# Low parts of the output weight's second half moved from GpSimd to VectorE, and a new order of the engines behind key tile 7

### Which function is being tuned?

```python
h = rms_norm(x, norm_gain)
proj = jnp.einsum('bsd,de->bse', h, w_in)            # 1024 -> q,k,v,gate of A and B, forget
qa, ka, va, ga, qb, kb, vb, gb, fb = jnp.split(proj, SPLITS, axis=-1)
qa, ka, qb, kb = rms_norm of each head (64 wide) with a gain
ya = window_attention(qa, ka, va, sinks, rel_bias_table)     # two chunks of 64 keys
log_f = jax.nn.log_sigmoid(fb + b_forget)
# forgetting attention, 8 heads: causal softmax of q.k/8 + c_t - c_s, c = cumsum(log_f)
yb = forgetting_attention(qb, kb, vb, log_f)
y = jnp.concatenate([ya * silu(ga), yb * silu(gb)], axis=-1)
x = x + jnp.einsum('bse,ed->bsd', y, w_out)
```

### Which lines change?

The four subtractions that make the low parts of WO1 leave GpSimd and go to VectorE, in `split_out_lo`, at three places. On TensorE the scores of units 2 and 3 leave key tile 7 for the gate projection GB (ahead of its k = 4, together with the turning of K7), the turning of K6 goes to k = 2, and the low units' turns, their scores of units 4 and 5 and the first two weighings go to k = 6 of GB. Behind that, the four gate turns alternate with output parts 0 to 3, and the remaining high units come behind them. ScalarE and VectorE are put in a matching order.

```diff
--- before.py
+++ after.py
@@ -449,12 +449,6 @@
 
             mask_c(6)
             mask_c(7)
-            for pair in range(4):
-                ks = slice(2 * pair, 2 * pair + 2)
-                pool.wait_ge(s_whi, split_no("WO1", pair))
-                nc.gpsimd.tensor_tensor(w_lo[0][:, ks, :], w_raw[:, ks, :], f32(w_hi[0][:, ks, :]),
-                                        ALU.subtract).then_inc(s_wolo[1], 1)
-
         @block.scalar
         def _(act):
             def split_v_hi(k):
@@ -711,39 +705,39 @@
 
             split_hi("WO0", range(3))
             square("K7")
-            store_turned("K6")
             split_hi("WO0", [3])
             root("K7")
+            store_turned("K6")
             nc.scalar.activation(warm, x_r[:, 0:1], ACT.Exp)
             exp_scores(0)
+            store_turned("K7")
             exp_scores(1)
             exp_scores(2)
-            store_turned("K7")
             store_probs(0)
             exp_scores(3)
-            store_y_hi(0)
             split_hi("WO1", [0])
             store_probs(1)
             split_hi("WO1", [1])
             exp_scores(4)
             store_probs(2)
             store_probs(3)
+            store_y_hi(0)
             exp_scores(5)
             store_probs(4)
             split_hi("WO1", [2])
             tanh(1, "GB", sig_b)
+            store_probs(5)
             exp_scores(6)
             exp_scores(7)
-            store_probs(5)
             split_hi("WO1", [3])
             store_gate_T(1)
-            store_probs(6)
+            store_gate_T(2)
             store_y_hi(1)
-            store_gate_T(2)
-            store_probs(7)
-            store_y_hi(2)
             store_gate_T(3)
             store_gate_T(4)
+            store_y_hi(2)
+            store_probs(6)
+            store_probs(7)
             store_y_hi(3)
             store_y_hi(4)
 
@@ -829,7 +823,7 @@
                     ks, s = slice(2 * pair, 2 * pair + 2), SLOT[chunk]
                     dve.wait_ge(s_whi, split_no(chunk, pair))
                     nc.vector.tensor_tensor(w_lo[s][:, ks, :], w_raw[:, ks, :], f32(w_hi[s][:, ks, :]),
-                                            ALU.subtract).then_inc(s_wolo[0], 1)
+                                            ALU.subtract).then_inc(s_wolo[int(chunk[2])], 1)
 
             def sum_squares(name):
                 g = groups(name)
@@ -1066,32 +1060,34 @@
                 dve.wait_ge(s_O, m + 1)
                 nc.vector.tensor_tensor(y_T[:, p, :], pv_T(p), gate_T[:, p, :], ALU.mult).then_inc(s_y, 1)
 
-            split_out_lo("WO0", [0])
-            bias_scores(2)
-            split_out_lo("WO0", [1])
-            bias_scores(3)
-            split_out_lo("WO0", [2])
+            split_out_lo("WO0", range(3))
             sum_squares("K7")
             split_out_lo("WO0", [3])
             scaled("K7")
-            for m in range(NP):
+            bias_scores(2)
+            scale_gate(0)
+            bias_scores(3)
+            for m in range(1, NP):
                 scale_gate(m)
-            store_y_lo(0)
             bias_scores(4)
             bias_scores(5)
+            split_out_lo("WO1", range(2))
+            store_y_lo(0)
             store_probs(4)
             bias_scores(6)
             bias_scores(7)
-            store_probs(5)
             set_gates(1, "GB", gate_b)
             for m in range(NP, NH):
                 scale_gate(m)
             store_weighed(4)
+            split_out_lo("WO1", [2])
+            store_y_lo(1)
+            store_probs(5)
+            split_out_lo("WO1", [3])
+            store_weighed(5)
             store_probs(6)
-            store_y_lo(1)
-            store_weighed(5)
+            store_y_lo(2)
             store_probs(7)
-            store_y_lo(2)
             store_weighed(6)
             store_y_lo(3)
             store_weighed(7)
@@ -1128,13 +1124,13 @@
                 if name is not None:
                     mm.then_inc(s_proj, 1)
 
-            def keys(t, between=()):
+            def keys(t):
                 if t < 2:
                     pe.wait_ge(s_va, t + 5)
                     pe.wait_ge(s_xms, 2 * t + 1)
                 else:
                     pe.wait_ge(s_kn, normed_no(f"K{t - 2}"))
-                project(f"K{t}", "K", ps[:, t % 2, :], hT_hi[:, t], hT_lo[:, t], t == 0, t == NT - 1, between)
+                project(f"K{t}", "K", ps[:, t % 2, :], hT_hi[:, t], hT_lo[:, t], t == 0, t == NT - 1)
 
             def own(name, between=()):
                 project(name, name, ps[:, BANK[name], :], rev_hi, rev_lo, True, True, between)
@@ -1380,42 +1376,40 @@
                     if k == NK - 1:
                         mm.then_inc(s_o, 1)
 
-            def turn_K7_and_first_probs():
+            def middle_scores():
+                scores(2)
                 turn_normed("K7")
+
+            def low_units():
                 turn_probs(0)
+                scores(4)
+                turn_probs(1)
+                weigh(0)
+                turn_probs(2)
+                turn_probs(3)
+                weigh(1)
 
             scores(0)
-            keys(7, {4: lambda: scores(2)})
-            turn_normed("K6")
-            own("GB", {6: turn_K7_and_first_probs})
-            scores(4)
-            turn_probs(1)
-            weigh(0)
-            turn_probs(2)
-            weigh(1)
-            turn_probs(3)
+            keys(7)
+            own("GB", {2: lambda: turn_normed("K6"), 4: middle_scores, 6: low_units})
+            weigh(2)
+            turn_probs(4)
             scores(6)
-            turn_probs(4)
-            weigh(2)
+            turn_probs(5)
             weigh(3)
-            turn_probs(5)
             weigh(4)
-            out_part(0)
-            out_part(1)
-            turn_gate(1)
+            for p in range(NP):
+                out_part(p)
+                turn_gate(p + 1)
+            weigh(5)
             turn_probs(6)
-            out_part(2)
-            weigh(5)
-            turn_gate(2)
+            out_part(4)
             turn_probs(7)
-            out_part(3)
-            turn_gate(3)
             weigh(6)
-            turn_gate(4)
-            out_part(4)
+            out_part(5)
             weigh(7)
-            for k in range(5, NK):
-                out_part(k)
+            out_part(6)
+            out_part(7)
 
 
 def bucket_one_hot():
```

### Where does the old version spend its time?

One profiled execution on the slowest core, in us unless ns is written; L12 is line 12 of the kernel. 1 busy time (PEld: TensorE's weight loads), 2 busy tenths in 40 slices (PEclk: granted clock), 3 DMA queues, 4 the chain that ended last, 5 costly groups with the idle time before them and its releaser, 6 DMA issues.

```text
span 177.4 us, 3264 instructions; the slowest of 8 cores (175.6 to 177.4 us)
## 1 busy us (share of the span) xinstructions
PE 166.8 (94%) x1250; PEld 143.7 (81%) x1250; DVE 118.0 (66%) x223; ACT 108.2 (61%) x196; POOL 36.6 (21%) x29
## 2 busy tenths in 40 slices
PE   7469999999999999999999999999999999997990
PEld 7469999899999889888878888887866855786880
DVE  0258548989979962795887884995169844796122
ACT  3359579950096748644779799575055999973100
POOL 2820000009900000100000010645024009550000
PEclk9999999999999999999999999999999999999999
DMA  4899999991005267019458973399940770400003
GB/s 74 146 316 263 205 306 266 315 351 75 4 4 171 66 220 257 0 57 344 135 190 268 243 260 145 138 242 320 267 130 4 224 240 9 122 0 4 0 4 120
DMA packets 12591, 28.84 MB, mean 163 GB/s; under 512 B 1336, under 2 KB 4128, under 8 KB 11296
## 3 DMA queue, kind: packets, MB, share of 16 engines
q1 hardware_dynamic: 12576, 28.64, 54.0%
HBM read 28.07 MB, written 0.56 MB: 161 GB/s over the span
## 4 chain that ended last, share of the span: by engine, by line
PE 84%; DMA 5%; DVE 3%; issue 3%; SPq 1%; ACT 0%; DVEq 0%
PE ps L1163 25%; PE ps L1112 15%; PE ps L1114 15%; PE ps L1113 15%; PE ps L1108 5%; DMA vf_raw<-w_vf_in 5%; PE ps L1304 3%; PE ps L1366 3%; PE ps L1257 1%; PE ps L1176 1%; PE ps L1336 1%; DVE prob_high L1022 1%; DVE small L1052 1%; DVE w_raw L1103 1%; PE ps L1280 1%
## 5 line engine op out<-in xcount | busy, mean ns | idle before, releaser
L496 ACT CAST w_hi<-w_raw 128x1024 fp32r<-128x1024 f32 (+1 forms) x32 | 30.9, 992 | 15.9 <-DVE x_sq L818 9.1
L1163 PE MATMUL ps<-vf_hi,hT_hi 128*128 128x256 f32 (+1 forms) x128 | 35.5, 285 | 3.7 <-ACT vf_hi L462 2.3
L1163 PE MATMUL ps<-vf_lo,hT_hi 128*128 128x256 f32 (+1 forms) x128 | 35.2, 283 | 0.4 <-DVE vf_lo L876 0.4
L1163 PE MATMUL ps<-vf_hi,hT_lo 128*128 128x256 f32 (+1 forms) x128 | 35.2, 283 | 0.0
L824 DVE TENSOR_TENSOR w_lo<-w_raw,w_hi 128x1024 fp32r<-128x1024 f32 (+1 forms) x24 | 27.9, 1203 | 7.4 <-ACT w_hi L496 7.4
L1163 PEld LDWEIGHTS ps<-vf_hi,hT_hi 128*128 128x128 f32 x128 | 23.7, 188 | 4.3 <-ACT vf_hi L462 2.5
L1112 PE MATMUL ps<-w_hi,hT_hi 128*128 128x512 f32 x64 | 25.8, 403 | 0.0
L1114 PE MATMUL ps<-w_hi,hT_lo 128*128 128x512 f32 x64 | 25.0, 391 | 0.0
L1113 PE MATMUL ps<-w_lo,hT_hi 128*128 128x512 f32 x64 | 25.0, 390 | 0.0
L1163 PEld LDWEIGHTS ps<-vf_lo,hT_hi 128*128 128x128 f32 x128 | 23.7, 188 | 0.6 <-DVE vf_lo L876 0.6
L1163 PEld LDWEIGHTS ps<-vf_hi,hT_lo 128*128 128x128 f32 x128 | 23.7, 188 | 0.0
(11 more groups left out here) (161 smaller groups left out, 325.8 us busy)
## 6 DMA issues: line engine op xcount, KB each, us to landing
w_raw<-w_main_in SPq DMA_DIRECT2D x10, 1024.0 KB, 6.8
w_raw<-w_out_in SPq DMA_DIRECT2D x4, 1024.0 KB, 9.0
xs<-xT_in SPq DMA_DIRECT2D x15, 256.0 KB, 8.9
vf_raw<-w_vf_in SPq DMA_DIRECT2D x8, 260.0 KB, 8.5
h_spare<-c_rows_dram SPq DMA_DIRECT2D x8, 256.0 KB, 10.7
kv_raw<-xqT_in SPq DMA_DIRECT2D x2, 512.0 KB, 13.3
w_raw<-w_sm_in SPq DMA_DIRECT2D x2, 512.0 KB, 4.6
h_spare<-c_rows_dram SPq DMA_DIRECT2D x8, 128.0 KB, 8.7
```

The source lines that it names most:

```text
L496: nc.scalar.copy(w_hi[SLOT[chunk]][:, ks, 0:c], w_raw[:, ks, 0:c]).then_inc(s_whi, 1)
L1163: mm = nc.tensor.matmul(dst, (hT_hi, hT_hi, hT_lo)[term][:, t, k, :], (vf_hi, vf_lo, vf_hi)[term][:, k, cols_v], start=(k == 0 and term == ...
```

### How fast was the old version?

| what | before |
|---|---|
| time, median of 3 runs | 178.97 us (178.75 to 179.24) |
| the profiled execution | 179.15 us, span 177.4 us on its slowest core, 175.6 to 177.4 us on all |
| TensorE matmul busy | 166.8 us, 94% |
| VectorE busy | 118.0 us, 66% |
| ScalarE busy | 108.2 us, 61% |
| GpSimd busy | 36.6 us, 21% |
| granted TensorE clock, mean of the slowest core | 1.000 of full speed |
| low part of a pair of weight tiles, VectorE, 128x1024 | 1203 ns each, the mean of 24 |
| low part of a pair of output weight tiles, GpSimd, 128x1024 | 2382 ns each, four of them |
| high part of such a pair, ScalarE | 992 ns each, the mean of 32 |
| share of the chain of waits | TensorE 84%, DMA 5%, VectorE 3%, issue 3% |

### Did it help?

Faster: a run takes 0.57% less time than it did.

The changed kernel took 178.45 us against 179.3 us for the kernel before, medians of 20 runs each, which lie 0.85 us apart. The ratio on record, which is not the quotient of these two medians, is 0.9943, 95% interval 0.9925 to 0.9961: faster by 1.0 us, with the interval from 0.7 to 1.3 us.

The account below looks back on a forecast made before the run. Behind key tile 7 TensorE was taken to bound the kernel, almost without a gap from 128 us to near 173 us. Terms -0.4 - 0.9 + 0.2 + 0.2 = -0.9 us gave 178.0 us, range 177.1 to 179.2 us.

Parts of the forecast that it names:

- the cause named for the larger part: Behind key tile 7: GpSimd's weight splitting stretched one VectorE gate scaling to 2.16 us instead of 0.35, delaying everything behind it 1.8 us.
- the 1.3 us that the prediction called the most that could be won: TensorE from 128 to near 173 us: only two waits, 0.9 and 0.4 us, its matmuls staying the same.
- The 0.4 us wait for the last score bias: TensorE's wait for VectorE: probabilities copy done before the scores, bias about 0.5 us ahead of need, gaining 0.4 us.
- The 0.9 us wait: TensorE's wait for VectorE's weighing product of unit 4: should go without GpSimd's work, gaining 0.9 us.
- The 0.2 us for two more changes between projection and transposes: TensorE, gate projection: two added changes between projection matmuls and small transposes cost 0.1 us each, 0.2 us in all.
- The 0.2 us for the gate copy on ScalarE: Second turned gate waits for its cast and copy behind the last exponential on full ScalarE: perhaps 0.2 us lost.
- VectorE's room for 4.9 us more: VectorE's four added low parts, 1.2 us each, should fit its idle time before 151.7 us and behind 161 us.
- The feared loss: Gate projection: three or four late turns of low units' probabilities cost TensorE 2 us, giving 180.2 us; slower: chance 0.13.

### Why was the prediction right, and which of its terms were not?

**The outcome.** Forecast were 178.0 us, about 1 us less than the kernel before (a sum of 0.9 us); measured were 178.45 us, a ratio of 0.9943 (0.9925 to 0.9961), which is 1.0 us less. Direction and size were right, and the cause named for the larger part was right. That the number fits so closely is in part luck: of the sum's terms, a gain of 0.4 us came out at 0.16 us, two costs of 0.2 us each did not appear, and TensorE's own timeline became 1.44 us shorter, more than the 1.3 us that the prediction called the most that could be won. Of these 1.44 us the time shows 1.0 us.

**The main cause: one GpSimd instruction that held up one VectorE instruction.** In the kernel before, GpSimd's fourth subtraction for the output weight ran from 157.58 us for 2.38 us; VectorE's scaling of the gate for pair 2 started at 157.96 us and ended at 160.12 us, 0.16 us behind it, in 2.16 us where its neighbours take 0.35 us. TensorE's next weighing, which needs VectorE's product behind that scaling, started at 161.23 us:

```profile
157.58 2.38 POOL L455 TENSOR_TENSOR w_lo<-w_raw,w_hi 128x1024 fp32r<-128x1024 f32 x1 [1.90 <-ACT w_hi L496]
```
```profile
160.06 0.28 PE L1114 MATMUL ps<-w_hi,yT_lo 128*128 128x256 f32 x1
161.23 1.15 PE L1366 MATMUL ps<-pT_high,v_b 128*64 128x64 f32 x32 [0.90 <-DVE h_spare L1067]
```

The prediction took this as the reason why TensorE waited 0.9 us for the product of unit 4, and that was right. With the old order kept and only the four low parts moved to VectorE, the kernel took 0.994 of the time (0.990 to 0.998), the scaling took 0.35 us, and the stretch from the first output product to TensorE's last matmul fell from 18.09 to 17.10 us. With the old order and GpSimd's fourth subtraction cut to an eighth of its columns, and nothing given to VectorE, that stretch was 17.09 us and the ratio 0.991 (0.989 to 0.994). With the new order but the low parts left on GpSimd, a scaling took 2.29 us again, the stretch was 17.66 us against the changed kernel's 16.81 us, and the ratio was 0.998 (0.996 to 1.001). So the move away from GpSimd is worth 0.85 to 0.99 us of the 1.44 us that TensorE's timeline gained, and the order alone, with the low parts on GpSimd, 0.57 us, a gain too small to be told from none in that run's time (the two together give a little less than their sum). In the time nothing of the order's gain is to be seen: the changed kernel's ratio is no lower than that of either variant with the old order (three runs each).

The Trainium skill, "SBUF — State Buffer", section "Who interferes with whom", says that a VectorE instruction with two SBUF inputs contends with a GpSimd instruction that reads SBUF, and that the shared ports are an exclusive lock. The traces agree: the scaling has both inputs in SBUF and ended 0.16 us behind GpSimd's subtraction both times, while a score bias, which has one input in PSUM, took 1.23 us at 153.58 us beside GpSimd's third subtraction (153.29 us, 2.39 us), as long as without it (1.22 us at 152.33 us).

**The 0.4 us wait for the last score bias: the step that failed.** The prediction said that VectorE's copy of turned probabilities would be out of the way, so that the bias would end 0.5 us ahead of need and the wait would go. The copy was out of the way, but the new order also puts the turn of unit 4 and the weighing of unit 2 ahead of the scores of units 6 and 7. The bias of unit 6 then waited 1.15 us for those scores and started at 152.35 us, where it had started at 152.33 us (22.91 us behind the first scores of the stage, where it had been 22.97 us); TensorE's wait went from 0.40 to 0.27 us, and the stretch from the first scores to the first output product became 0.16 us shorter (25.51 to 25.35 us), not 0.4 us. With the weighing of unit 2 moved behind those scores, one line, the wait was gone and that stretch was 25.06 us. The prediction had the copy right and put the scores too early: it did not count that the new order holds them back behind that turn and that weighing.

**The 0.9 us wait: right, and a little larger.** Taking it away shortened the stretch behind the first output product by 0.99 us. By the starts, the weighing came 1.17 us behind the last narrow output product (160.06 to 161.23 us); with the low parts on VectorE and the old order it came 0.21 us behind it (159.88 to 160.09 us). The difference is 0.96 us. The listed idle time of 0.9 us counts from a modelled end, so starts are the better measure.

**The 0.2 us for two more changes between projection and transposes: wrong in sign.** With GpSimd out of the way in both, the new order's stretch from the first output product to the last matmul is 0.29 us shorter than the old order's (16.81 against 17.10 us), and neither has a wait inside it. So the new order saves there instead of costing, and this is what took the gain beyond the two waits. In the changed kernel an output part with a gate turn ahead of the next is 1.51 us from start to start (156.33 to 157.84 us):

```profile
156.33 0.48 PE L1108 MATMUL ps<-w_hi,yT_hi 128*128 128x512 f32 x1
...
157.82 0.27 PE L1104 MATMUL ps<-ident,gate_b 128*128 128x128 f32 x1
157.84 0.48 PE L1108 MATMUL ps<-w_hi,yT_hi 128*128 128x512 f32 x1
...
159.33 0.27 PE L1104 MATMUL ps<-ident,gate_b 128*128 128x128 f32 x1
159.36 0.48 PE L1108 MATMUL ps<-w_hi,yT_hi 128*128 128x512 f32 x1
```

Two output parts with nothing between them were 1.41 us apart in the kernel before (170.27 to 171.68 us), so a single turn between two parts costs 0.10 us in all. Three of the four turns stand so in the new order. In the old order three of the four stood beside weighings or turns of probabilities and took 0.20 to 0.26 us each to the next start. The prediction counted the number of changes and gave each the price of a change behind long scores; a lone transpose came out cheaper. That this accounts for all of the 0.29 us was read from the starts and not tried by itself.

**The 0.2 us for the gate copy on ScalarE: not there.** ScalarE copied the first turned gate at 156.86 us; the next turn needed it at 157.82 us.

**VectorE's room for 4.9 us more: right.** The first two low parts ran from 147.08 us in its idle time, and the last at 160.45 us was followed by 0.68 us of idle time. VectorE's own subtraction takes 1.22 us where GpSimd's took 2.38 us, and no wait of TensorE in the changed kernel's trace leads to one of these four.

**The feared loss: on another turn than the one named.** The prediction's way to slower was late turns of the low units' probabilities. In the changed kernel's profiled run none was late. What the new order did use up is the slack at the turning of K7, which moved from ahead of the gate projection's k = 6 to ahead of its k = 4: it started 0.05 to 0.06 us behind VectorE's scaling of K7, on all 8 cores, where the kernel before had 0.20 to 0.26 us. What can delay that scaling is again GpSimd. In every kernel its last mask addition overlapped VectorE's low parts of WO0, and the first three of them took 4.3 us in the changed kernel. Where the last two additions came late enough, behind their DMA, to overlap them, the three took 5.1 us on one core of the new order with GpSimd's low parts, where TensorE then waited 0.6 us for K7, and 5.3 us on one core of the variant with the earlier scores, where it waited 0.8 us. The kernel before had both overlaps on one core (one low part took 1.98 us) and no wait for K7.

The slowest core sets the time, and this fits the part of the gain that is missing. Over all their runs the mean core of the changed kernel is 1.36 us faster than that of the kernel before (175.24 against 176.60 us), near the 1.44 us of TensorE's timeline, but the slowest core only 0.89 us (176.78 against 177.67 us). The slowest core lies 1.2 to 1.5 us above the mean in the three kernels with the new order, and 0.8 to 1.1 us in the three with the old one. That the waits for K7 make this difference is not shown: the changed kernel's one profiled run has none, and no run took them away.

### What carries over to other kernels?

When one VectorE instruction takes several times as long as its equals, look at what GpSimd runs over the same microseconds and at where it ends: narrowing or moving that one instruction can be worth more than a new order of everything around it, and a run that only narrows it shows so. When a wait is removed by taking away what ended last, ask what the new order puts second; here the scores took the place of the copy. After a move that brings a dependent step forward, count the slack of every step that it now depends on, also on the cores where a DMA lands late. When a gain on TensorE's timeline does not arrive in the time, compare the mean of the cores with the slowest core over all runs: if the mean has it, the rest is lost on single cores.

### What did the runs show of the hardware?

- GpSimd's subtraction held VectorE's instructions only where both of VectorE's inputs were in SBUF: the 0.35 us scaling took 2.16 and 2.29 us and ended 0.16 us behind GpSimd both times; score biases that read PSUM stayed at 1.22 to 1.23 us, and the gate's product with PSUM at 0.68 us. A GpSimd subtraction of 0.46 us, which overlapped the start of the scaling by 0.09 us, left it at 0.35 us.
- The hold goes the other way as well. In the kernel before one mask addition of GpSimd took 1.16 us, and the next of the same size 1.89 us, where VectorE's low part had started 0.36 us ahead of it; VectorE's next low part then started while the addition still ran and took 1.46 us instead of 1.22 us:

```profile
130.49 1.16 POOL L445 TENSOR_TENSOR h_spare<-h_spare,mask_high 128x512 f32<-128x512 f32 x1 [6.46 <-DMA h_spare<-c_rows_dram]
133.59 1.89 POOL L445 TENSOR_TENSOR h_spare<-h_spare,mask_high 128x512 f32<-128x512 f32 x1 [1.94 <-DMA h_spare<-c_rows_dram]
```
```profile
133.23 1.23 DVE L831 TENSOR_TENSOR w_lo<-w_raw,w_hi 128x1024 fp32r<-128x1024 f32 x1 [0.60 <-ACT w_hi L496]
...
135.10 1.46 DVE L831 TENSOR_TENSOR w_lo<-w_raw,w_hi 128x1024 fp32r<-128x1024 f32 x1
```

- A single 128x128 transpose between two output parts cost TensorE 0.10 us; beside small f32 products (weighings and turns of probabilities) it took 0.20 to 0.26 us to the next start.
